# One head's search for experts: in one piece in front of dot 6, or in two parts in front of dots 4 and 8

**Profile.** One profiled execution on the slowest core, in us unless ns is written; L12 is line 12 of the kernel. 1 busy time (PEld: TensorE's weight loads), 2 busy tenths in 40 slices (PEclk: granted clock), 3 DMA queues, 4 the chain that ended last, 5 costly groups with the idle time before them and its releaser, 6 DMA issues.

```text
span 2534.4 us, 32770 instructions
## 1 busy us (share of the span) xinstructions
PE 2101.2 (83%) x11162; PEld 1503.0 (59%) x11162; DVE 1368.8 (54%) x2201; ACT 795.8 (31%) x1055; POOL 1451.6 (57%) x882
## 2 busy tenths in 40 slices
PE   5999999999799999985778877877777777777776
PEld 4998999988799999985424434422223322222222
DVE  6387667666442223236756656756645444444444
ACT  4666665666356545331111011111101100001000
POOL 2466666556689888756766566645544443333432
PEclk9999999999899999997899989999999999999999
DMA  8888898888656665647999999999999999999997
GB/s 240 223 227 212 211 226 209 224 222 213 157 175 189 190 184 182 220 137 282 384 386 380 392 403 375 415 422 378 409 421 422 422 421 421 422 422 422 422 422 303
DMA packets 295306, 784.75 MB, mean 310 GB/s; under 512 B 16484, under 2 KB 215860, under 8 KB 228660
## 3 DMA queue, kind: packets, MB, share of 16 engines
q0 software_dynamic: 86976, 585.14, 61.1%
q1 hardware_dynamic: 208260, 198.72, 25.5%
HBM read 733.47 MB, written 2.10 MB: 290 GB/s over the span
## 4 chain that ended last, share of the span: by engine, by line
DMA 35%; PE 24%; POOL 14%; issue 14%; DVE 9%; ACT 2%; POOLq 0%; DVEq 0%; SPq 0%; ACTq 0%
DMA mem_b<-in_peer_v,route 19%; POOL wlo L442 12%; DMA gain<-in_peer_u,route 9%; PE ps L779 7%; PE ps L537 5%; PE ps L539 5%; PE ps L538 5%; DMA wlo<-spare 2%; DMA wlo<-raw_all 1%; DMA raw_all<-in_w_in 1%; DMA mem_a<-in_peer_u,route 1%; DVE gain L1611 1%; DMA mem_a<-in_peer_v,route 1%; POOL mem_b L467 1%; DVE mem_b L1606 1%
## 5 line engine op out<-in xcount | busy, mean ns | idle before, releaser
L779 PE MATMUL ps<-mem_b,rinv 128*128 128x512 f32 x1920 | 910.3, 620 | 300.8 <-DMA mem_b<-in_peer_v,route 245.2
L779 PEld LDWEIGHTS ps<-mem_b,rinv 128*128 128x128 f32 x1920 | 358.8, 196 | 833.8 <-issue 497.0
L442 POOL TENSOR_TENSOR wlo<-raw_all,whi 128x1024 fp32r<-128x1024 f32 x264 | 748.8, 2843 | 154.1 <-ACT whi L811 153.5
L537 PE MATMUL ps<-h_split,whi 128*128 128x272 f32 (+1 forms) x2064 | 610.6, 296 | 51.4 <-POOL wlo L442 25.5
L539 PE MATMUL ps<-h_split,wlo 128*128 128x272 f32 (+1 forms) x2064 | 595.3, 288 | 0.0
L538 PE MATMUL ps<-h_split,whi 128*128 128x272 f32 (+1 forms) x2064 | 594.4, 288 | 0.0
L467 POOL DMA_INDIRECT mem_b<-in_peer_v,route x248 | 276.6, 1115 | 471.9 <-PE ps L779 410.6
L811 ACT ACTIVATE whi<-raw_all 128x1024 fp32r<-128x1024 f32 x312 | 328.0, 1057 | 389.1 <-PE ps L539 367.2
L537 PEld LDWEIGHTS ps<-h_split,whi 128*128 128x128 f32 x2064 | 396.6, 192 | 69.7 <-issue 34.1
L1611 DVE CUSTOM_DVE_ANT_0 gain<-gain,rows 128x2048 f32<-128x2048 f32 x120 | 289.0, 2409 | 258.8 <-DMA gain<-in_peer_u,route 258.8
L538 PEld LDWEIGHTS ps<-h_split,whi 128*128 128x128 f32 x2064 | 396.1, 192 | 5.1 <-issue 4.8
(11 more groups left out here) (259 smaller groups left out, 2123.7 us busy)
## 6 DMA issues: line engine op xcount, KB each, us to landing
raw_all<-in_w_in SPq DMA_DIRECT2D x160, 512.0 KB, 4.7
wlo<-raw_all POOLq DMA_DIRECT2D x48, 512.0 KB, 6.9
wlo<-spare POOLq DMA_DIRECT2D x44, 512.0 KB, 7.1
spare<-in_w_in SPq DMA_DIRECT2D x36, 512.0 KB, 7.6
raw_all<-in_ssd_out SPq DMA_DIRECT2D x32, 512.0 KB, 3.4
raw_all<-in_cf_out SPq DMA_DIRECT2D x32, 512.0 KB, 3.4
raw_all<-in_w_o SPq DMA_DIRECT2D x32, 512.0 KB, 3.4
raw_all<-in_peer_wq SPq DMA_DIRECT2D x32, 512.0 KB, 13.9
```

The costliest lines, as they stand in the source:

```text
L442: pool.tensor_tensor(wlo[q][:, :, :], raw[q][:, :, :], f32(whi[q][:, :, :]), ALU.subtract).then_inc(lo_ready[q], 1)
L537: pe.matmul(o, w_hi, hi, start=(k == 0), stop=False)
L779: last = pe.matmul(v_bank(tile_v, c), diag[b], vbuf[b][:, c * 512:(c + 1) * 512], start=False, stop=False, skip_group_check=True)
```

**Old kernel.**

| what | value |
| --- | --- |
| median of 3 runs | 2535.28 us (2534.09 to 2537.12) |
| the profiled execution's own time, and its span | 2536.27 us, 2534.4 us |
| PE, DVE, ACT, POOL busy over the span | 83%, 54%, 31%, 57% |
| GB/s moved in a step with a search (1404.30 to 1497.00 us) | 390 |
| GB/s moved in 85 us of the steps without one (2200 to 2285 us) | 422 |
| chain that ended last, largest shares | DMA 35%, PE 24%, POOL 14%, issue 14%, DVE 9% |

**Computes.**

```python
def peer(xf, peer_wq, peer_keys, peer_u, peer_v):
    q = (xf @ peer_wq).reshape(T, PEER_HEADS, 2, PEER_DKEY // 2)
    s = jnp.einsum('thsk,shnk->thsn', q, peer_keys).astype(jnp.float32)
    top_s, top_i = lax.top_k(s, PEER_TOPK)
    cand_s = top_s[:, :, 0, :, None] + top_s[:, :, 1, None, :]
    cand_i = top_i[:, :, 0, :, None] * PEER_NKEYS + top_i[:, :, 1, None, :]
    best_s, best_j = lax.top_k(cand_s.reshape(T, PEER_HEADS, 256), PEER_TOPK)
    idx = jnp.take_along_axis(cand_i.reshape(T, PEER_HEADS, 256), best_j, axis=-1)
    gate = jax.nn.softmax(best_s, axis=-1)
    ...
    def block(args):                  # 128 tokens at a time
        xt, it, gt = args
        ue = peer_u[it]               # gathered rows, 8 KB each
        act = jax.nn.gelu(jnp.einsum('td,thkd->thk', xt, ue), approximate=False) * gt
        ve = peer_v[it]               # gathered rows, 8 KB each
        return jnp.einsum('thk,thkd->td', act, ve)
```

**Patch.**

`find_experts` gets a list of parts. The part "best" holds the first 9 of its 17 counted steps: the largest 16 of each score row, the 256 sums of pairs, the best 16 of those, and the differences for the gates. The part "pick" turns the places of the best 16 into numbers of experts, the last 8 counted steps. In steps 1 to 6 "best" now stands in front of dot 4 and "pick" in front of dot 8, where both stood in front of dot 6. The instructions themselves are the same ones, and all other searches (heads 0 and 1 of the first tile, and those for the second tile in step 7) stay as they are.

```diff
+BEST_STEPS = 9
...
-            def find_experts(h, j, tiles=range(NT)):
+            def find_experts(h, j, tiles=range(NT), parts=("best", "pick")):
...
-                local = [0]
+                local = [0 if "best" in parts else BEST_STEPS]
...
+                if "best" in parts:
...
+                    last.then_inc(gexp_in, 1)
+                    assert local[0] == BEST_STEPS, local[0]
+                if "pick" in parts:
+                    dve.tensor_scalar(part[:, 0, tt, :], bestj[:, tt, :], 4, None, ALU.logical_shift_right)
...
+                    last.then_inc(topk_done, 1)
+                    assert local[0] == TOPK_STEPS, local[0]
...
-                    if k == 6 and finds and tile_v is not None:
-                        find_experts(s + 1, 1 - par)
+                    if k == 4 and finds and tile_v is not None:
+                        find_experts(s + 1, 1 - par, parts=("best",))
+                    if k == 8 and finds and tile_v is not None:
+                        find_experts(s + 1, 1 - par, parts=("pick",))
```

More of the change, by code:

```diff
@@ L1457, in hold @@
                     settle(dve)
[L1459 to L1524, removed]
+                if "best" in parts:
+                    if tiles[0]:
+                        def sc(q):
+                            return late_scores[:, 2 * h + q - 2, :]
+                    else:
+                        def sc(q):
+                            return scs[j][:, q, :]
+                    dve.wait_ge(sc_copied, h + 3)
+                    settle(dve)
+                    for q in qq:
+                        last = dve.max(topv[:, q, 0:8], sc(q))
+                    done(last)
+                    hold()
+                    for q in qq:
+                        dve.max_index(topi[:, q, 0:8], topv[:, q, 0:8], sc(q))
+                        last = dve.match_replace(left[:, q, :], topv[:, q, 0:8], sc(q), LOW)
+                    done(last)
+                    hold()
+                    for q in qq:
+                        last = dve.max(topv[:, q, 8:16], left[:, q, :])
+                    done(last)
+                    hold()
+                    for q in qq:
+                        last = dve.max_index(topi[:, q, 8:16], topv[:, q, 8:16], left[:, q, :])
+                    done(last)
+                    for t in tiles:
+                        last = dve.tensor_tensor(cand[:, t, :].rearrange("p (a b) -> p a b", a=TOPK),
+                                                 topv[:, 2 * t, :].unsqueeze(2).to_broadcast([P, TOPK, TOPK]),
+                                                 topv[:, 2 * t + 1, :].unsqueeze(1).to_broadcast([P, TOPK, TOPK]),
+                                                 ALU.add)
+                    done(last)
+                    hold()
+                    dve.tensor_copy(topif[:, 2 * tt.start:2 * tt.stop, :], topi[:, 2 * tt.start:2 * tt.stop, :])
+                    for t in tiles:
+                        last = dve.max(bestv[:, t, 0:8], cand[:, t, :])
+                    done(last)
@@ L1525, in find_experts @@
                     hold()
                     for t in tiles:
-                        last = dve.tensor_tensor(hot[:, t, :, :], hot[:, t, :, :],
-                                                 keyno[:, t, :].unsqueeze(1).to_broadcast([P, TOPK, TOPK]), ALU.mult)
+                        dve.max_index(bestj[:, t, 0:8], bestv[:, t, 0:8], cand[:, t, :])
+                        last = dve.match_replace(cand2[:, t, :], bestv[:, t, 0:8], cand[:, t, :], LOW)
                     done(last)
                     hold()
-                    done(dve.tensor_reduce(pick[:, s, tt, :], hot[:, tt, :, :], AX.X, ALU.add))
+                    for t in tiles:
+                        last = dve.max(bestv[:, t, 8:16], cand2[:, t, :])
@@ L1532, in find_experts @@
+                    done(last)
                     hold()
[L1533 to L1538, removed]
+                    for t in tiles:
+                        last = dve.max_index(bestj[:, t, 8:16], bestv[:, t, 8:16], cand2[:, t, :])
@@ new lines, in find_experts @@
+                    done(last)
+                    hold()
+                    for t in tiles:
+                        last = dve.tensor_scalar(gates[:, ds(h + t * PH, 1), :].rearrange("p a b -> p (a b)"),
+                                                 bestv[:, t, :], bestv[:, t, 0:1], None, ALU.subtract)
+                    last.then_inc(gexp_in, 1)
+                    assert local[0] == BEST_STEPS, local[0]
+                if "pick" in parts:
+                    dve.tensor_scalar(part[:, 0, tt, :], bestj[:, tt, :], 4, None, ALU.logical_shift_right)
+                    done(dve.tensor_scalar(part[:, 1, tt, :], bestj[:, tt, :], 15, None, ALU.bitwise_and))
+                    hold()
+                    done(dve.tensor_copy(partf[:, :, tt, :], part[:, :, tt, :]))
+                    hold()
+                    for s in range(2):
+                        keyno = topif.rearrange("p (t s) i -> p s t i", s=2)[:, s, :, :]
+                        done(dve.tensor_tensor(hot[:, tt, :, :], partf[:, s, tt, :].unsqueeze(3).to_broadcast([P, n, TOPK, TOPK]),
+                                               iota16[:, :].unsqueeze(1).unsqueeze(1).to_broadcast([P, n, TOPK, TOPK]),
+                                               ALU.is_equal))
+                        hold()
+                        for t in tiles:
+                            last = dve.tensor_tensor(hot[:, t, :, :], hot[:, t, :, :],
+                                                     keyno[:, t, :].unsqueeze(1).to_broadcast([P, TOPK, TOPK]), ALU.mult)
+                        done(last)
+                        hold()
+                        done(dve.tensor_reduce(pick[:, s, tt, :], hot[:, tt, :, :], AX.X, ALU.add))
+                        hold()
+                    for t in tiles:
+                        last = dve.scalar_tensor_tensor(
+                            idx[:, ds(h + t * PH, 1), :].rearrange("p a b -> p (a b)"),
+                            pick[:, 0, t, :], float(NK), pick[:, 1, t, :], ALU.mult, ALU.add)
+                    last.then_inc(topk_done, 1)
+                    assert local[0] == TOPK_STEPS, local[0]
```

**Estimate beforehand.** Transfers of gathered rows were taken to set the pace, with VectorE's search holding back gathers. Six steps gaining 4.4 us each, 26 us off 2535.3, gave about 2509 us, between 2500 and 2525.

**Effect.** Run time went down by 1.0%.

| what | before | after |
| --- | --- | --- |
| median (lowest to highest) | 2534.69 us (2530.47 to 2537.12) | 2506.63 us (2503.47 to 2508.95) |
| profiled execution's own time, and its span | 2536.27 us, 2534.4 us | 2505.15 us, 2503.2 us |
| steps 1 to 6 of the retrieval, from dot 0 of step 1 to dot 0 of step 7 | 537.3 us at 394 GB/s | 509.0 us at 416 GB/s |
| from there to the last dot | 715.8 us | 717.2 us |

The ratio is 0.9899, with a 95% interval of 0.9882 to 0.9915. The kernel became 28.1 us faster by the medians, and steps 1 to 6 alone became 28.3 us shorter. The bytes moved there are the same, 212 MB by length times rate, so the whole gain of these steps is a higher rate. (Of the two profiled executions the one after is 4.8 us shorter ahead of step 1 as well, and 1.4 us longer from step 7 on; the instructions are the same there, so both are taken for scatter between executions.)

What follows compares the result with a forecast made beforehand.

Steps and rivals of the forecast that it cites:

- What bounds the kernel there: In the retrieval, transfers of gathered rows set the pace; VectorE has slack but holds back gathers when away too long.
- The size of the hole: During the search before dot 6, 8 us at 191 and 176 GB/s against about 420: worth 4.5 us.
- The first part costs nothing: Pause of about 11.5 us before dot 4, which is done before GpSimd reaches its gather at 1436.48: close to no cost.
- The second part leaves no hole: Pause of about 6.2 us, shorter than the 11 us or so that transfers in flight lasted: no hole.
- The slower way: First pause among GpSimd's low parts makes dots 4 and 5 late, larger hole before slot 8: about 2545 us, chance 0.07.

**Why the prediction was right.**

The prediction said 2509 us, between 2500 and 2525; measured were 2506.63 us, with steps 1 to 6 shorter by 28.3 us where it had reckoned 26.

The words used here: in each of its steps VectorE makes 16 dots (each the product of gathered `peer_u` rows with the tokens, summed), one for each slot, and GpSimd starts a gather of either table for each slot. The search is VectorE's choice of the next head's experts. The low parts are four `tensor_tensor` of 128x1024 with which GpSimd prepares a projection's weights in slots 4 to 7. A stand is idle time of GpSimd in front of a gather of `peer_u`; a hole is time lost because too little is in flight.

**Main cause.** Before the change VectorE made no dot for 17.7 us while it searched. GpSimd, whose gathers wait for the dot four slots back, stood 13.4 to 14.8 us in five of six steps; what was in flight ran out, and the DMA engines fell to 191 and 176 GB/s for 8 us in step 3. Steps 1 to 6 moved 394 GB/s. With the search in two parts no such stand arises (3.5 us at most in steps 1 to 5, 9.09 us in step 6), and they move 416 GB/s. The holes under 330 GB/s that closed account for 24.4 of the 28.3 us. With the search split but its first part left where the whole had been, the kernel took 2506.29 us: the split alone gives the gain. With the search in one piece moved to dot 4 it took 2523.98 us: the earlier place gives about a third. With no search it took 2511.24 us, and its steps 2 to 4 lasted 85.5 to 85.7 us as they do after the change: the transfers set the rest.

**What bounds the kernel there: right.** The prediction had the transfers set the pace, with a search that holds back gathers. The windows confirm both.

**The size of the hole: right on average, wrong in its spread.** It was read from one step of six, as 4.5 us or a little less, and multiplied by six. The six steps gave back 3.5, 5.0, 7.1, 5.4, 0.3 and 7.1 us, 4.7 on average. Step 5 had no hole: there GpSimd got its last free gather away 9.8 us into the search, not 6.2, and stood 10.05 us. Steps 3 and 6 gave more. Step 6 has no low parts on GpSimd and had the longest stand, 14.79 us, with a hole of 5.9 us; in step 3 the hole was 4.6 us, so 2.5 us of its gain lie outside it. More steps of the same trace would have shown before the run that the hole isn't alike in all. That the total held is in part luck: the misses cancelled.

**The first part costs nothing: right, by a path that was partly wrong.** The prediction had GpSimd reach the gather that needs dot 4 no earlier than before, about when the dot is done, since its low parts hold it up. After the change GpSimd was ready sooner, at 1418.7 us of the trace, when the first part was just ending, and stood 3.49 us. It was faster by 4.1 us, counted from dot 0. Of these, 3.8 us are the gathers for slots 6 and 7, which took 2.84 and 2.83 us beside dots 4 and 5 before and 0.96 us each beside the search after. The kernel before had, for slot 6:

```profile
1424.05 3.41 DVE L1611 CUSTOM_DVE_ANT_0 gain<-gain,rows 128x2048 f32<-128x2048 f32 x1 [3.21 <-DMA gain<-in_peer_u,route]
```

```profile
1425.45 2.84 POOL L467 DMA_INDIRECT mem_a<-in_peer_u,route  x1 [0.16 <-issue]
```

The gather ended 0.83 us after the dot. In steps 1 to 6 of the kernel after, all 84 gathers that began beside a dot ended 0.81 to 0.85 us after it, and the 94 that met no dot took 0.94 to 1.07 us: such a gather waits for the dot.

The stand was still far from the 10.05 us that the transfers in flight had bridged in step 5 of the kernel before, so the conclusion held. In step 6 the reason given didn't apply at all: no low parts hold GpSimd up there, it stood 9.09 us in the first pause, and only what was in flight kept a hole away.

The Trainium skill, "SBUF — State Buffer", section "SBUF: two separate sides", says that VectorE and GpSimd share a pair of ports, held for a whole instruction by whoever starts first, and that a VectorE operation with two inputs in SBUF takes it only against a GpSimd instruction that reads SBUF. The dots have two inputs in SBUF, and a gather reads its row numbers there (`route`). The trace agrees: 2.84 us for the gather at 1425.45 us of the kernel before, beside a dot, and 0.96 us for the one at 1416.48 us after, beside one-input instructions of the search.

**The second part leaves no hole: right.** In step 3 the gathers for slots 10 and 11 started 0.30 us after the instructions ahead of them. With the second part's work made twice, so that the second pause grew from 6.2 to 12.1 us, the kernel took 2513.74 us, 7 us more for 35 us of added work.

**The slower way: did not come about.** It had VectorE and GpSimd slow one another under the low parts, and a time of 2545 us. Such slowing is real. With the search in one piece moved to dot 4, two instructions of it lasted 3.26 us together in one step, where they take 0.74 us alone, and the stand grew to 13.54 us. With the second part's work made twice and the first part just where the change has it, the same happened in two of the six steps (first pauses of 13.9 us), yet GpSimd then stood 6.7 us, and no hole came of it. The profiled execution of the changed kernel had first pauses of 11.3 to 11.7 us; in its step 3 the low part began 0.85 us after these two instructions had ended, so they missed each other by little, and no run shows how often they meet in this kernel.

**What stays open.** The longest stand that leaves no hole can't be given as one number. Stands of 9.09 and 10.05 us left none, and stands of 8.78 to 9.23 us in the kernel with one piece at dot 4 left 0.8 to 2.4 us. That what is in flight differs when the stand begins would explain it, but isn't shown. With 35 us of further work in the second part the kernel took 7 us more: its longest stands were 7.1 to 9.1 us, and its holes explain about half of the 7 us at most; the rest stays open.

**What to carry to other kernels.**

An engine with slack may still set the pace if other engines' transfers wait for it: what counts is not its busy share but its longest absence, held against how long what is in flight lasts. Look for one or two windows in which the DMA rate halves, go back to the transfer that starts again there, and read its idle time. Then cut the long piece so that a few of the awaited instructions come in between; where exactly the parts stand mattered less here (2506.29 us with the first part at dot 6, 2506.63 at dot 4), and a step that has the same piece and no hole tells how much absence is free.

**What the hardware showed that was not expected.**

- A gather's instruction on GpSimd took 0.94 to 1.07 us where it met no dot. Where it began beside a dot with two inputs in SBUF, it ended 0.81 to 0.85 us after the dot, in all 84 cases of steps 1 to 6 of the kernel after, so it lasted up to 3 us. Over the whole span GpSimd's busy time fell from 1451.6 to 1431.9 us and VectorE's from 1368.8 to 1358.2 us, with the same number of instructions on either.
- Two `tensor_tensor` of 128x256 on VectorE, 0.74 us together when alone, took 3.25 to 3.26 us beside a `tensor_tensor` of 128x1024 on GpSimd, in three steps of two kernels. The `MAX8` instructions beside such a one took 0.87 us for four, as ever.
